# Loading and multiplying the second-last expert's w2 ahead of the last expert's w1

## The chip, the core and the metric

The kernel runs on one core of one Trainium2 chip. The metric is the device time of one execution in microseconds (us), the median of several runs. A profile is one execution, recorded by the hardware; times inside it count from its first instruction. TensorE is called PE in the rows, VectorE DVE, ScalarE ACT, GpSimd POOL and SyncE SP.

## What is computed

One decoder layer over 512 tokens of width 1024: a token mixer, then a mixture of 32 experts of which each token uses four, then a last norm. Only the experts matter here:

```python
def clamped_swiglu(hu):
    x_glu, x_lin = hu[..., :D_FF], hu[..., D_FF:]
    x_glu = jnp.minimum(x_glu, SWIGLU_LIMIT)
    x_lin = jnp.clip(x_lin, -SWIGLU_LIMIT, SWIGLU_LIMIT)
    return x_glu * jax.nn.sigmoid(SWIGLU_ALPHA * x_glu) * (x_lin + 1.0)
...
    def expert_block(args):
        xb, e = args
        act = clamped_swiglu(xb @ w1[e] + b1[e])
        return act @ w2[e] + b2[e]
```

Each token's output is the sum of its four experts' rows, weighted by the router's gates and added to the residual; the last norm follows. All data is float32. w1 of one expert is 8 MB, w2 is 4 MB.

## The kernel before

**Experts.** After the mixer the experts run one after the other, in an order that the kernel sorts by their token counts (place 0 to 31; "expert 31" below is the one in the last place). Each place has a fixed size, B (big: 64 rows, and 32 more handled as a second part, with more matmuls) or S (small: 64 rows); `KINDS` (line 50) lists them. Places 25, 26, 28 and 30 are big; 27, 29 and 31 are small.

**The ring of weights.** All weights of the experts are read once, by SP, in loads of two slots (2 MB). A ring of 18 slots (`RING`) holds them. Each expert has 12 slot numbers (`PER`): 8 of w1 and 4 of w2. `w1_slot` and `w2_slot` (lines 331 to 337) give the numbers; number n lies in ring slot n % 18. Numbers count upward in the order of use: w1 of expert i, then w2 of expert i-1. The matmuls add 6 to the semaphore `slot_used` per slot, and SP waits for `slot_used` to be high enough before it loads number n over n-18 (`wait_free`, line 448; `load`, line 452). The last two loads, w2 of expert 31, follow at line 493. `arrived` (line 339) holds what TensorE waits for at each slot.

**TensorE.** `compute(i)` (line 952) does: w1 of expert i (`first_product`, with the biases in `w1_bias`); the transposes of the rows of expert i+1 (`turn_block`); a wait until ScalarE has taken result i-2 out of PSUM (`y_ready`); w2 of expert i-1 (`second_product`) into PSUM bank `B_Y`; and the transposes of the activations of expert i (`turn_act_of`). After the loop comes w2 of expert 31, into the banks of w1 (`B_GLU`). `second_product` needs the transposed activations in SBUF (`actT_ready`), which ScalarE copies there. In the rows w1 matmuls are lines 888 and 895, w2 matmuls 914 and 920, biases 781, 784, 901 and 904, transposes 846.

**VectorE** clamps the two halves of w1's result, multiplies and writes the activation (`elementwise`, line 1404; lines 1373 to 1395). **ScalarE** in `evacuate(i)` (line 1702) takes result i-2 out of PSUM with the gates as scale (`result`, lines 1690 and 1691), copies the transposed activations of expert i-1 and the transposed rows of expert i+1 (line 1662 and 1664), and computes the sigmoid of expert i (line 1685). **GpSimd** (`move`, line 1902) fetches rows and scatters result i-2 to DRAM with one indirect DMA, two for a big expert (lines 1864 and 1867).

**The end.** Each token's four rows lie sorted by the place of their expert, so the first set of rows (one row per token) can only hold results of experts up to 28, the second up to 29, the third up to 30. SP loads set k once these scatters have landed (`y_out`) and once w1 of expert 31 is used up (line 509), because the rows go into ring slots 6 to 13. A set is four loads of 0.5 MB. VectorE adds each to the residual (line 1428). The fourth set waits for all scatters (`all_scattered`); then come the adds, the squares (line 1733) and the norm (line 1450), and the output is stored.

```python
                for k in range(TOPK - 1):
                    sp.wait_ge(slot_used, USES * (w1_slot(E - 1, KT - 1) + 1))
                    for b in range(2):
                        sp.wait_ge(y_out[b], scatters(b, E - TOPK + k))
                    load_row(k)
```

Of the kernel before, what the change touches and what calls it, by code (L numbers as in the profile page):

```python
# [18 lines left out]
KT = D // P  # L19
# [9 lines left out]
E = 32  # L29
# [3 lines left out]
W2_SLOTS = 4  # L33
W2_K = KT // W2_SLOTS
PER = KT + W2_SLOTS
RING = 18
RING_B = 4
ROWS_AT = 6
USES = 6
# [11 lines left out]
BIG = [kind == "B" for kind in KINDS]  # L51
# [28 lines left out]
def layer_kernel(nc, x, g_mix, w_in, conv_w, sinks, g_attn_out, g_conv_out, w_out,  # L80
                 g_ffn, w_router, b_router, w1, b1, w2, b2, g_final, out):
    ctx = ExitStack()
    with ctx:
# [7 lines left out]
        def sem(name):  # L91
            return ctx.enter_context(nc.semaphore(name))
# [161 lines left out]
        def ring(r, n=1):  # L254

            if r < PER:
                return ring_a[:, r:r + n, :]
            if r < PER + RING_B:
                return ring_b[:, r - PER:r - PER + n, :]
            return ring_c[:, r - PER - RING_B:r - PER - RING_B + n, :]  # L260
# [9 lines left out]
        def width(view, big):  # L270

            return view[:, 0:HALF * KT + (QUARTER * KT if big else 0)]

        B_GLU, B_BOTH, B_LIN, B_Y, B_T = 0, 1, 2, 4, 6
        ps_glu = ps[:, B_GLU:B_BOTH + 1, :].rearrange("p b n -> p (b n)")


# [5 lines left out]
        slot_in = {r: sem(f"slot_in{r}") for r in range(0, RING, 2)}  # L283
# [33 lines left out]
        slot_used, slot_ready = sem("slot_used"), sem("slot_ready")  # L317
# [12 lines left out]

        def w1_slot(i, k):

            return i * PER - W2_SLOTS + k if i else k

        def w2_slot(i, k):

            return (i + 1) * PER + W2_SLOTS + k if i < E - 1 else E * PER - W2_SLOTS + k

        arrived = {}
        landed = [0] * RING  # L340
        for i in range(E + 1):
            firsts = [(w1_slot(i, k), 2) for k in range(0, KT, 2)] if i < E else []
            firsts += [(w2_slot(i - 1, k), 2) for k in range(0, W2_SLOTS, 2)] if i else []
            for n, width_n in firsts:
                landed[n % RING] += 16
                for m in range(n, n + width_n):
                    arrived[m] = slot_in[n % RING], landed[n % RING]
        assert sorted(arrived) == list(range(E * PER))

        def spare_slot(c):  # L350

# [10 lines left out]
        def scatters(parity, upto):  # L362

            return 16 * sum(1 + BIG[i] for i in range(parity, upto + 1, 2))
# [24 lines left out]
        def _(sp):  # L389
# [48 lines left out]
            def load_w1(e, k, r):  # L438

                src = w1[0, e].rearrange("(s p j) n -> p s (j n)", p=P, j=2)  # L440
                sp.dma_start(ring(r, 2).rearrange("p j n -> p (j n)"), src[:, k // 2, :]).then_inc(slot_in[r], 16)

            def load_w2(e, k, r):

                src = w2[0, e].rearrange("(s p j) n -> p s (j n)", p=P, j=2 * W2_K)
                sp.dma_start(ring(r, 2).rearrange("p j n -> p (j n)"), src[:, k // 2, :]).then_inc(slot_in[r], 16)

            def wait_free(n):

                sp.wait_ge(slot_used, USES * (n - RING + 1))  # L450

            def load(i, _parity):

                if i == 2:
                    sp.wait_ge(order_ready, 1)
                ids.append(sp.value_load(order_row[0:1, i:i + 1], min_val=0, max_val=E - 1))
                for k in range(0, KT, 2):
                    n = w1_slot(i, k)
                    wait_free(n + 1)
                    load_w1(ids[i], k, n % RING)  # L460
                for k in range(0, W2_SLOTS, 2):
                    n = w2_slot(i - 1, k)
                    wait_free(n + 1)
                    load_w2(ids[i - 1], k, n % RING)

            ids = [0, 1]

# [20 lines left out]
            for k in range(2, W2_SLOTS, 2):  # L488
                wait_free(w2_slot(0, k) + 1)
                load_w2(0, k, w2_slot(0, k) % RING)  # L490
            for i in range(2, E):
                load(i, i % 2)
            for k in range(0, W2_SLOTS, 2):
                n = w2_slot(E - 1, k)
                wait_free(n + 1)
                load_w2(ids[E - 1], k, n % RING)

            y_dram_v = y_dram.rearrange("(t p k) n -> k p t n", p=P, k=TOPK)

            def load_row(k):  # L500

                for t in range(TB):
                    sp.dma_start(y_rows(k, t), y_dram_v[k][:, t, :]).then_inc(yrow_in[k][t], 16)

            n_ovf = overflow_count(sp)
            with sp.If(n_ovf < 1):

                for k in range(TOPK - 1):
                    sp.wait_ge(slot_used, USES * (w1_slot(E - 1, KT - 1) + 1))
                    for b in range(2):  # L510
                        sp.wait_ge(y_out[b], scatters(b, E - TOPK + k))
                    load_row(k)
# [26 lines left out]
        def _(pe):  # L539
# [237 lines left out]
            def w1_bias(big, parity):  # L777

                for b, at in ((B_GLU, 0), (B_LIN, FF)):
                    for half in range(2):  # L780
                        mm(ps[half * HALF:(half + 1) * HALF, b, :], bias_sel[:, parity, half * HALF:(half + 1) * HALF],
                           bias_split[:, at + half * 512:at + (half + 1) * 512], start=True, stop=False)
                for q in range(4 if big else 0):
                    mm(ps[q * QUARTER:(q + 1) * QUARTER, B_BOTH, :], bias_sel[:, parity, q * QUARTER:(q + 1) * QUARTER],
                       quarter_cols(bias_split[:, 0:2 * FF], q),
                       start=True, stop=False, tile_position=(0, q * QUARTER))
# [148 lines left out]
            def first_product(i, parity):  # L935

                if i:
                    pe.wait_ge(cur_ready, i + 1)
                    pe.wait_ge(glu_ready, i)
                    pe.wait_ge(lin_ready, i)  # L940
                    w1_bias(BIG[i], parity)
                pe.wait_ge(rows_ready, 2 * (i + 1))
                w1_product(BIG[i], parity, lambda k: (w1_slot(i, k) % RING, *arrived[w1_slot(i, k)]),
                           x_of_lines if i < PICKED else x_of_parts,
                           amid=(third_sums, lambda: turn_act_of(0))[i] if i < 2 else None)

            def second_product(i, parity, bank):

                pe.wait_ge(actT_ready, 2 * (i + 1))
                w2_product(BIG[i], parity, lambda k: (w2_slot(i, k) % RING, *arrived[w2_slot(i, k)]), bank)  # L950

            def compute(i, parity):
                first_product(i, parity)
                if i < E - 1:
                    turn_block(i + 1)
                if i:
                    if i >= 2:
                        pe.wait_ge(y_ready, i - 1)
                    else:
                        pe.wait_ge(ovf_ready, 1)  # L960
                    second_product(i - 1, 1 - parity, B_Y)
                    turn_act_of(i)

            turn_block(0)
            expert_blocks(compute)
            pe.wait_ge(lin_ready, E)
            second_product(E - 1, 1, B_GLU)

            def overflow(o, i):
                pe.wait_ge(rows_ovf, (o + 1) * 32)  # L970
# [491 lines left out]
        def _(act):  # L1462
# [203 lines left out]
            def turned_rows(i, big):  # L1666

                act.wait_ge(rows_turned, i + 1)
                if isinstance(i, int) and i < PICKED:
                    for b in range(2):  # L1670
                        a.activation(rowsT[:, 4 * b:4 * b + 4, :], ps[:, B_T + b, 0:4 * MANY].rearrange("p (k t) -> p k t", k=4), ACT.Copy).then_inc(rows_ready, 1)  # L1671
                else:
                    turned(blockT, big, rows_ready)
# [6 lines left out]
            def sigmoid(i, big):  # L1680

                act.wait_ge(glu_ready, i + 1)
                if not (isinstance(i, int) and i == 0):
                    act.wait_ge(actv_ready, i)
                a.activation(width(sig, big), width(glu_c, big), ACT.Sigmoid, scale=ALPHA).then_inc(sig_ready, 1)  # L1685
# [7 lines left out]
            def result(i, parity, bank):  # L1693

                act.wait_ge(slot_used, USES * (w2_slot(i, W2_SLOTS - 1) + 1))
                if i == 0:
                    act.wait_ge(slots_ready, 1)
                elif i >= 2:
                    act.wait_ge(y_out[parity], scatters(parity, i - 2))
                gated(BIG[i], parity, bank, slots[:, 0:2, i, :])  # L1700

            def evacuate(i, parity):
                if i >= 2:
                    result(i - 2, parity, B_Y)
                if i:
                    turned_act(i - 1, BIG[i - 1])
                if i < E - 1:
                    turned_rows(i + 1, BIG[i + 1])
                sigmoid(i, BIG[i])

            act.wait_ge(h2_stored, 16 * TB)
            turned_rows(0, BIG[0])
            expert_blocks(evacuate)
            turned_act(E - 1, BIG[E - 1])
            result(E - 2, 0, B_Y)
            result(E - 1, 1, B_GLU)

            def overflow(o, i):
                turned_rows(i, True)
# [253 lines left out]
```

## Time and profile before

| | us |
|---|---|
| median of 3 runs | 1226.74 |
| lowest and highest run | 1225.46, 1228.3 |
| span of the profiled execution, first to last instruction | 1226.3 |
| TensorE busy | 1162.8 (95%) |
| VectorE, ScalarE, GpSimd busy | 308.3, 191.5, 172.8 |
| moved by DMA | 454.40 MB, mean 371 GB/s |

A busy share is a mean over the whole span; what limits a stretch is read from the waits in that stretch. The rows of a timeline give the start, the time from there to the end of the merged instructions, and in brackets the idle time just before them with what ended it. A load's time to landing runs from its issue by SP or GpSimd to the last part of its completion. Of the profiled execution only the span is known; it is 0.4 us under the median.

### The profile page before, as it was taken

The page shows a single profiled execution, that of the slowest core. Times are in us where ns is not written, and L with a number is a line of the kernel's source. Part 1 is how long each engine was busy: PE and PEld are TensorE (multiplying, and loading weights), DVE is VectorE, ACT ScalarE, POOL GpSimd, SP SyncE. Part 2 cuts the span into 40 slices and gives each one's busy share as a digit, 9 for nine tenths or more (in the row PEclk, how much of TensorE's full clock was granted, in tenths as well). Part 3 has the DMA queues.
Part 4 walks back from the last instruction along what each step waited for, and adds up shares of the span by engine and source line. Part 5 has one row for each costly group of instructions (what it writes and reads, how often), then busy time and mean ns, then how long its engine had stood idle before and what let it go on. Part 6 is the DMA issues. An engine that isn't in the chain of part 4 may idle for free. (4 is left out here: it accounts for less than half of the span.)

```text
span 1226.3 us, 16482 instructions
## 1 busy us (share of the span) xinstructions
PE 1162.8 (95%) x7056; PEld 482.0 (39%) x7056; DVE 308.3 (25%) x492; ACT 191.5 (16%) x379; POOL 172.8 (14%) x250
## 2 busy tenths in 40 slices
PE   5999999999999999999999999999999999999980
PEld 4777787333333333333333333333333333333320
DVE  4677757422111010101101010110101011010117
ACT  4453522010110101001000000110000011000002
POOL 6000100331201111110111111011111101111000
PEclk9999999799999999999999999999999999999995
DMA  9500675899999999999999999999999999999996
GB/s 338 149 1 1 213 307 187 302 364 423 424 428 426 426 426 427 425 424 428 425 425 426 426 427 423 428 426 426 426 427 424 427 427 425 425 426 424 427 379 235
DMA packets 51180, 454.40 MB, mean 371 GB/s; under 512 B 13076, under 2 KB 13348, under 8 KB 26432
## 3 DMA queue, kind: packets, MB, share of 16 engines
q1 hardware_dynamic: 42864, 434.16, 85.4%
q0 software_dynamic: 7664, 17.05, 3.7%
q10 hardware_dynamic: 576, 2.10, 0.4%
q8 instruction: 58, 0.95, 0.3%
q14 instruction: 18, 0.15, 0.0%
HBM read 442.73 MB, written 15.12 MB: 373 GB/s over the span
## 5 line engine op out<-in xcount | busy, mean ns | idle before, releaser
L888 PE MATMUL ps<-ring_a,blockT 128*64 128x512 f32 x1216 | 268.5, 594 | 5.2 <-DMA ring_a<-in_w 5.2
L1373 DVE TENSOR_SCALAR glu_c<-ps 128x768 f32<-128x768 f32 (+1 forms) x32 | 26.9, 841 | 790.6 <-PE ps L895 497.5
L914 PE MATMUL ps<-ring_a,actT 128*64 128x512 f32 x688 | 155.1, 595 | 0.5 <-DMA ring_a<-in_w 0.5
L888 PEld LDWEIGHTS ps<-ring_a,blockT 128*64 128x64 f32 x1216 | 84.2, 137 | 177.3 <-issue 162.8
L888 PE MATMUL ps<-ring_b,blockT 128*64 128x512 f32 x480 | 107.5, 595 | 5.9 <-DMA ring_b<-in_w 5.9
L1662 ACT ACTIVATE blockT<-ps 128x512 f32<-128x512 f32 x29 | 17.3, 597 | 547.2 <-PE ps L846 547.2
L1848 POOL DMA_INDIRECT scores<-h_rows,slots x29 | 30.6, 1055 | 492.2 <-PE ps L846 491.3
L914 PEld LDWEIGHTS ps<-ring_a,actT 128*64 128x64 f32 x688 | 47.2, 136 | 87.3 <-issue 84.2
L895 PE MATMUL ps<-ring_a,blockT 128*32 128x512 f32 x672 | 80.0, 615 | 0.0
L1864 POOL DMA_INDIRECT expert_rows<-normed,slots x32 | 33.4, 1043 | 270.5 <-ACT normed L1691 270.2
L888 PEld LDWEIGHTS ps<-ring_b,blockT 128*64 128x64 f32 x480 | 32.8, 137 | 74.2 <-issue 63.0
L920 PE MATMUL ps<-ring_a,actT 128*32 128x256 f32 x736 | 44.5, 382 | 0.0
L561 PE MATMUL ps<-xnT_hi,ring_r 128*128 128x512 f32 x144 | 39.9, 423 | 4.3 <-ACT ring_r L1492 2.2
L1395 DVE TENSOR_TENSOR glu_c<-lin_c,sig 128x512 f32<-128x512 f32 (+1 forms) x50 | 42.9, 915 | 3.4 <-ACT sig L1685 2.8
L895 PEld LDWEIGHTS ps<-ring_a,blockT 128*32 128x32 f32 x672 | 19.2, 108 | 57.9 <-issue 57.9
L914 PE MATMUL ps<-ring_c,actT 128*64 128x512 f32 x176 | 39.9, 596 | 0.8 <-DMA ring_c<-in_w 0.8
L888 PE MATMUL ps<-ring_a,rowsT 128*64 128x512 f32 x160 | 36.8, 616 | 1.0 <-ACT rowsT L1671 1.0
L888 PE MATMUL ps<-ring_c,blockT 128*64 128x512 f32 x160 | 36.1, 593 | 0.5 <-DMA ring_c<-in_w 0.5
L914 PE MATMUL ps<-ring_b,actT 128*64 128x512 f32 x160 | 36.4, 596 | 0.0
L565 PE MATMUL ps<-xnT_lo,ring_r 128*128 128x512 f32 x144 | 36.2, 394 | 0.0
L1690 ACT ACTIVATE normed<-ps,slots 128x256 f32<-128x256 f32 x18 | 8.5, 473 | 173.5 <-PE ps L920 173.5
L568 PE MATMUL ps<-xnT_hi,ring_r 128*128 128x512 f32 x144 | 35.6, 389 | 0.0
(318 smaller groups left out, 1162.3 us busy)
## 6 DMA issues: line engine op xcount, KB each, us to landing
ring_a<-in_w SPq DMA_DIRECT2D x129, 2048.0 KB, 31.0
ring_b<-in_w SPq DMA_DIRECT2D x42, 2048.0 KB, 33.5
ring_c<-in_w SPq DMA_DIRECT2D x21, 2048.0 KB, 34.6
ring<-in_w_in SPq DMA_DIRECT2D x12, 768.0 KB, 18.1
ring_a<-expert_rows SPq DMA_DIRECT2D x12, 512.0 KB, 17.9
X<-in_x SPq DMA_DIRECT2D x8, 512.0 KB, 6.4
ring<-in_w_out SPq DMA_DIRECT2D x8, 512.0 KB, 4.6
h_rows<-normed ACTq DMA_DIRECT2D x4, 512.0 KB, 3.4
```

What stands on the lines that cost most here:

```text
L561: mm(ps[:, bank, :], high[:, k, :], xnT_hi[:, k, :], start=(k == 0), stop=False)
L565: mm(ps[:, bank, :], high[:, k, :], xnT_lo[:, :, k, :], start=False, stop=False)
L568: ins = mm(ps[:, bank, :], low[:, k, :], xnT_hi[:, k, :], start=False, stop=(k == KT - 1))
L888: ins = mm(ps[half * HALF:(half + 1) * HALF, b, :], x_of(k)[0], ring(r)[:, 0, at + half * 512:at + (half + 1) * 512], start=False, stop=(k ...
L895: mm(ps[q * QUARTER:(q + 1) * QUARTER, B_BOTH, :], x_of(k)[1], quarter_cols(w, q), start=False, stop=(k == KT - 1), tile_position=(0, q * ...
L914: ins = mm(ps[half * HALF:(half + 1) * HALF, bank, :], actT[:, s % 2 * W2_K + j, s // 2 * HALF:(s // 2 + 1) * HALF], ring(r)[:, 0, j * D + ...
L920: ins = mm(ps[q * QUARTER:(q + 1) * QUARTER, bank + 1, 0:256], actT[:, 4 + j, s * QUARTER:(s + 1) * QUARTER], ring(slot(s)[0])[:, 0, j * D ...
L1373: v.tensor_scalar(width(glu_c, big), width(ps_glu, big), LIMIT, None, ALU.min).then_inc(glu_ready, 1)
L1395: ins = v.tensor_tensor(turned.rearrange("p (k q) -> p q k", k=n), a_in.rearrange("p (q k) -> p q k", k=n), b_in.rearrange("p (q k) -> p q ...
L1662: a.activation(out[:, 0:4, :], ps[:, B_T, :].rearrange("p (c t) -> p c t", c=4), ACT.Copy).then_inc(done, 1 if big else 2)
L1848: g.indirect_dma_start(gathered[:, 0:512], None, h2_halves, bass.IndirectOffsetOnAxis(lists[:, HALVES, 0:1], 0), bounds_check=last_half_to ...
L1864: g.indirect_dma_start(y_halves, bass.IndirectOffsetOnAxis(slots[:, HALVES, i, 0:1], 0), gated_y[:, parity, 0:512], None, bounds_check=las ...
```

## The change

It does three things. First, w2 of expert 30 gets the slot numbers 368 to 371 and w1 of expert 31 the numbers 372 to 379 (before: w1 368 to 375, w2 376 to 379); SP loads and TensorE multiplies in that order, and TensorE transposes the activations of expert 31 after its w1, with no w2 between. ScalarE takes result 29 and result 30 out of PSUM after copying the activations of expert 30 and before the last sigmoid. Second, the result of expert 29 goes into PSUM bank 3, so that w2 of expert 30 need not wait for it. Third, row set k waits until its own ring slots are used for the last time (numbers 367, 369 and 371) in place of the whole of w1 of expert 31.

```diff
-        B_GLU, B_BOTH, B_LIN, B_Y, B_T = 0, 1, 2, 4, 6
+        B_GLU, B_BOTH, B_LIN, B_FREE, B_Y, B_T = 0, 1, 2, 3, 4, 6
+        def y_bank(i):
+            return {E - 3: B_FREE, E - 1: B_GLU}.get(i, B_Y)
...
         def w1_slot(i, k):
+            if i == E - 1:
+                return i * PER + k
             return i * PER - W2_SLOTS + k if i else k
         def w2_slot(i, k):
-            return (i + 1) * PER + W2_SLOTS + k if i < E - 1 else E * PER - W2_SLOTS + k
+            return (i + 1) * PER + W2_SLOTS + k if i < E - 2 else (i + 1) * PER - W2_SLOTS + k
...
+        def last_in(r):
+            return E * PER - 1 - (E * PER - 1 - r) % RING
...
-            for i in range(2, E):
-                load(i, i % 2)
-            for k in range(0, W2_SLOTS, 2):
-                n = w2_slot(E - 1, k)
-                wait_free(n + 1)
-                load_w2(ids[E - 1], k, n % RING)
+            for i in range(2, E - 1):
+                all_of_w1(i)
+                all_of_w2(i - 1)
+            all_of_w2(E - 2)
+            all_of_w1(E - 1)
+            all_of_w2(E - 1)
...
-                    sp.wait_ge(slot_used, USES * (w1_slot(E - 1, KT - 1) + 1))
+                    sp.wait_ge(slot_used, USES * (last_in(ROWS_AT + 2 * k + 1) + 1))
...
             def compute(i, parity):
+                if i == E - 1:
+                    second_product(i - 1, 1 - parity, B_Y)
                 first_product(i, parity)
                 if i < E - 1:
                     turn_block(i + 1)
-                if i:
+                if 0 < i < E - 1:
                     if i >= 2:
                         pe.wait_ge(y_ready, i - 1)
                     else:
                         pe.wait_ge(ovf_ready, 1)
-                    second_product(i - 1, 1 - parity, B_Y)
+                    second_product(i - 1, 1 - parity, y_bank(i - 1))
+                if i:
                     turn_act_of(i)
...
             def evacuate(i, parity):
-                if i >= 2:
-                    result(i - 2, parity, B_Y)
+                if 2 <= i < E - 1:
+                    result(i - 2, parity, y_bank(i - 2))
                 if i:
                     turned_act(i - 1, BIG[i - 1])
                 if i < E - 1:
                     turned_rows(i + 1, BIG[i + 1])
+                else:
+                    result(i - 2, parity, y_bank(i - 2))
+                    result(i - 1, 1 - parity, y_bank(i - 1))
                 sigmoid(i, BIG[i])
...
-            result(E - 2, 0, B_Y)
-            result(E - 1, 1, B_GLU)
+            result(E - 1, 1, y_bank(E - 1))
```

`all_of_w1(i)` and `all_of_w2(i)` are the two halves of the old `load`.

## Rows read from the trace of the kernel before

**Rows 1.** Windows: stretch, length, busy us per engine, granted clock, DMA share, GB/s.

```profile
1100.00:1168.00 68.00, 63.54 (x384) 20.92 (x380) 7.42 (x10) 5.82 (x11) 4.63 (x6) 1.00 1.01 426
1194.00:1200.00 6.00, 3.60 (x18) 1.15 (x14) 5.21 (x5) 2.10 (x3) 1.39 (x1) 0.99 0.32 123
```

**Rows 2.** Timeline of TensorE, 1151 to the end: start, us, what, idle before.

```profile
1151.06 7.03 PE L914 MATMUL ps<-ring_a,actT 128*64 128x512 f32 x32
1158.02 0.87 PE L846 MATMUL ps<-ident,glu_c 128*128 128x128 f32 x6
...
1168.16 3.65 PE L888 MATMUL ps<-ring_b,blockT 128*64 128x512 f32 x16 [1.84 <-DMA ring_b<-in_w]
1173.07 3.65 PE L888 MATMUL ps<-ring_b,blockT 128*64 128x512 f32 x16 [1.25 <-DMA ring_b<-in_w]
...
1177.94 3.65 PE L914 MATMUL ps<-ring_c,actT 128*64 128x512 f32 x16 [0.77 <-DMA ring_c<-in_w]
...
1188.83 0.66 PE L846 MATMUL ps<-ident,glu_c 128*128 128x128 f32 x4
1190.33 0.41 PE L901 MATMUL ps<-bias_split,bias_sel 96*64 96x512 bf16 x2 [0.84 <-ACT actT L1662]
1190.54 7.06 PE L914 MATMUL ps<-ring_a,actT 128*64 128x512 f32 x32
```

**Rows 3.** The chain that ended last, two of its pieces: start, us, what.

```profile
1198.62 1.67 DMA expert_rows<-normed,slots
...
1207.98 4.04 DMA ring_b<-expert_rows
```

**Rows 4.** Landing of single loads: weights issued 1122.14, 1148.77, 1154.87; first row load, 1176.79.

```profile
DMA to landing us min/median/max: 40.5/40.5/40.5
...
DMA to landing us min/median/max: 34.0/34.0/34.0
...
DMA to landing us min/median/max: 37.8/37.8/37.8
...
DMA to landing us min/median/max: 17.1/17.1/17.1
```

**Rows 5.** Timeline of ScalarE: end of expert 30's copy, and expert 31's copy.

```profile
1159.43 0.38 ACT L1664 ACTIVATE actT<-ps 128x256 f32<-128x256 f32 x1
...
1189.59 0.60 ACT L1662 ACTIVATE actT<-ps 128x512 f32<-128x512 f32 x1 [11.43 <-PE ps L846]
```

**Rows 6.** DMA queues, 1192 to 1199.2, GpSimd's queue: packets, MB, share.

```profile
q0 software_dynamic: 128, 0.26, 9.4%
```

**Rows 7.** Timeline of GpSimd: the scatter of expert 29.

```profile
1159.60 0.99 POOL L1864 DMA_INDIRECT expert_rows<-normed,slots  x1 [7.99 <-ACT normed L1691]
```

**Rows 8.** Timeline of VectorE: expert 31's activation, third set's and fourth set's adds.

```profile
1176.80 0.69 DVE L1373 TENSOR_SCALAR glu_c<-ps 128x512 f32<-128x512 f32 x1 [21.86 <-PE ps L888]
...
1178.92 1.06 DVE L1395 TENSOR_TENSOR glu_c<-lin_c,sig 128x512 f32<-128x512 f32 x1
...
1205.24 4.92 DVE L1428 TENSOR_TENSOR X<-X,ring_a 128x1024 f32<-128x1024 f32 x4 [0.69 <-DMA ring_a<-expert_rows]
1212.10 2.53 DVE L1428 TENSOR_TENSOR X<-X,ring_b 128x1024 f32<-128x1024 f32 x2 [1.94 <-DMA ring_b<-expert_rows]
```

**Rows 9.** TensorE's timeline early in the kernel, and one window there (columns as rows 1).

```profile
50.54 1.98 PE L561 MATMUL ps<-xnT_hi,ring_r 128*128 128x512 f32 x8
...
59.89 3.66 PE L561 MATMUL ps<-xnT_hi,ring_r 128*128 128x512 f32 x8 [2.07 <-DVEq L1094]
...
60.00:63.00 3.00, 3.00 (x7) 2.37 (x8) 2.95 (x4) 3.00 (x4) 0.00 (x0) 0.50 0.02 5
```

**Rows 10.** Timeline of SP: the row loads of the first three sets.

```profile
1176.79 25.14 SPq L503 DMA_DIRECT2D ring_a<-expert_rows  x12
```

**Rows 11.** Landing of single scatters (line 1864): issued 1198.62, and 1191.40.

```profile
DMA to landing us min/median/max: 7.9/7.9/7.9
...
DMA to landing us min/median/max: 3.3/3.3/3.3
```

More of the change, by code:

```diff
@@ L331, in w1_slot @@
         def w1_slot(i, k):
+            if i == E - 1:
+                return i * PER + k
             return i * PER - W2_SLOTS + k if i else k
         def w2_slot(i, k):
-            return (i + 1) * PER + W2_SLOTS + k if i < E - 1 else E * PER - W2_SLOTS + k
+            return (i + 1) * PER + W2_SLOTS + k if i < E - 2 else (i + 1) * PER - W2_SLOTS + k
         arrived = {}
         landed = [0] * RING
[L341 to L348, printed above, removed]
+        for n in range(0, E * PER, 2):
+            landed[n % RING] += 16
+            for m in range(n, n + 2):
+                arrived[m] = slot_in[n % RING], landed[n % RING]
+        assert sorted(arrived) == sorted([w1_slot(i, k) for i in range(E) for k in range(KT)] + [w2_slot(i, k) for i in range(E) for k in range(W2_SLOTS)])
+        assert not BIG[E - 3] and not BIG[E - 1]
+        def last_in(r):
+            return E * PER - 1 - (E * PER - 1 - r) % RING
         def spare_slot(c):
@@ L450, in wait_free, with all_of_w1 @@
                 sp.wait_ge(slot_used, USES * (n - RING + 1))
-            def load(i, _parity):
+            def all_of_w1(i):
                 if i == 2:
@@ L460, in load, with all_of_w2 @@
                     load_w1(ids[i], k, n % RING)
+            def all_of_w2(i):
                 for k in range(0, W2_SLOTS, 2):
-                    n = w2_slot(i - 1, k)
+                    n = w2_slot(i, k)
                     wait_free(n + 1)
-                    load_w2(ids[i - 1], k, n % RING)
+                    load_w2(ids[i], k, n % RING)
             ids = [0, 1]
@@ L966, in _ @@
             pe.wait_ge(lin_ready, E)
-            second_product(E - 1, 1, B_GLU)
+            second_product(E - 1, 1, y_bank(E - 1))
             def overflow(o, i):
```

## The prediction

> **What bounds the kernel now.** I read the page first, then the windows of the last 130 us, then the chain of waits, and last the timeline of the stretch that the change reorders. The page has TensorE busy for 95% of the span (the table above), but that is not the limit near the end: from 1100 to 1168 the DMA engines are fully occupied (share 1.01, 426 GB/s), while TensorE has 63.54 of 68 us of work [rows 1]. Expert weights arrive as a stream of 2 MB loads, one per 4.9 us; TensorE starts three of its last pieces at 1168.16, 1173.07 and 1177.94, each after a wait for DMA [rows 2]. After the stream ends the chain is serial: w2 of expert 31 from 1190.54 for 7.06 us, so to 1197.60 [rows 2], then its scatter at 1198.62, then the loading of the fourth set of expert rows at 1207.98 [rows 3], then the last adds and norms, to 1226.3. So the tail takes 1226.3 - 1197.6 = 28.7 us after TensorE's last matmul, and what moves that matmul moves the end.
>
> **What stays.** The slot numbers still count upward in the order in which TensorE uses them, each load is still 2 MB, and SP still waits for the same counts. The last weight load is issued at 1154.87 (start of the landing in [rows 4]), when TensorE is in w2 of expert 29, which the change leaves in its place (1151.06 to 1158.02 [rows 2]). So up to 1158.02 I take both kernels as equal. The loads also land at the same times; only their contents change places: the loads landing by 1162.6 (the second of them: 1122.14 + 40.5) were the first two of w1 of expert 31 and are now w2 of expert 30, and the landings at 1168.1, 1173.0, 1177.9 and 1182.8 (1148.77 + 34.0) now all belong to w1 of expert 31. w2 of expert 31 still lands at 1187.8 and 1192.7 (1154.87 + 37.8) [rows 4]. The expert number, read into a register before w1, is read four instructions later: nothing.
>
> **TensorE's new order, step by step.**
> - At 1158.02 the activations of expert 30 are transposed (0.87 us) and copied by ScalarE, which ends at 1159.43 + 0.38 = 1159.81 [rows 2, 5]. So far w1 of expert 31 covered this. Now TensorE waits, about 1.0 us. With the biases, about 0.5 us (a small expert's take 0.41 [rows 2]), w2 of expert 30 starts at 1160.5. Both of its loads are there (the second landed at 1162.6, needed at 1165.9). It takes 1188.83 - 1177.94 = 10.9 us [rows 2] and ends at 1171.4.
> - w1 of expert 31: biases again 0.5 us, then 16 matmuls per load at 7.03 / 2 = 3.52 us [rows 2]. Three loads last to 1182.5; the fourth lands at 1182.8 or later, so DMA sets it.
> - The scatter of expert 30 used to be issued at 1191.4, beside the end of the weights. Now it goes about 1172.6, ahead of the last three landings, and takes its share of the DMA engines. Its second part moved most of 0.26 MB [rows 6], 0.6 us at 426 GB/s. The scatter of expert 29, issued at 1159.60, bears this out: the landings around its 8 us are 1162.6 and 1168.1, 5.5 us apart in place of 4.9 [rows 2, 4, 7]. So the fourth load lands at 1183.4, and w1 ends 3.65 us later [rows 2], at 1187.1.
> - Now the exposed chain. VectorE needs from 1176.72 (end of w1) to 1179.98, 3.26 us, for the clamps, the product and the activation [rows 8]; ScalarE's sigmoid lies within. Another 0.1 us is the step to TensorE. From the start of the transposes (1188.83) to the first w2 matmul (1190.54) are 1.71 us [rows 2], ScalarE's copy at 1189.59 included [rows 5]. Before, w2 of expert 30 lay over VectorE's part; now nothing does. 1187.1 + 3.26 + 0.1 + 1.71 = 1192.2.
> - w2 of expert 31 takes 7.06 us, to 1199.2; its second load (1193.3 with the scatter's 0.6) is there in time. That is 1.6 us later than 1197.6. What the order gains, the removed waits of 1.84, 1.25 and 0.77 us, it pays back in the 1.0 us, in a smaller wait before the fourth load, and in an uncovered chain of 5.1 us.
> - **The clock.** Before w2 of expert 31 TensorE now stands idle 3.4 us, transposes for 0.66 us, and is idle again for 1.0 us. In this trace the granted clock fell to 0.50 (1.2 GHz) after an idle of 2.07 us, and the eight matmuls that followed at 59.89 took 3.66 us where eight of the same line took 1.98 at 50.54, at 2.4 GHz; from 60 to 63 the clock was 0.50 [rows 9]. It did not fall after the idles of 1.84 and 1.25 us [rows 2]. An idle of 3.4 us is longer than the one that cost the clock, so I take that price, 3.66 - 1.98 = 1.7 us. The bounds are 0 (it holds, or recovers within the idle) and 7.1 us (all of w2 at half speed).
>
> The Trainium skill (TensorE: Matmul & The Clock Gate, section "HAM oscillation — how this bites in real kernels") tells of a kernel whose waits for DMA let the clock fall, so that each group of matmuls behind a wait starts slow. By that rule the 1.7 us belongs in the sum, by the idles of 1.84 us alone it would not; the fall at 59.89 agrees with it, and no run here yet shows it for this wait.
>
> **The row loads.** The first set now needs only w2 of expert 29 (1158.0); the second needs the first half of w2 of expert 30 (1165.9) and the scatter of 29; the third needs the scatter of 30 (about 1181). SP issued twelve of them from 1176.79 [rows 10]. They go behind weights that are all issued, in the same queue, and there they wait: a load issued at 1176.79 landed 17.1 us later, at 1193.9 [rows 4], just behind the last weights. I therefore give the earlier issue nothing. SP may stand in an issue for longer, but behind it waits only the fourth set, which needs the last scatter. Nor is there anything to win from an earlier third set: VectorE is through with it at 1205.24 + 4.92 = 1210.2, and then waits for the fourth, at 1212.10 [rows 8]. On ScalarE the copy of the transposed activations moves ahead of the result of 29, whose scatter goes about 1.6 us later; its readers wait for the weights anyway. The result of 30 precedes the last sigmoid, 16 us early. PSUM bank 3 and the dropped wait for the result cost nothing.
>
> **Sum.** 1.6 + 1.7 = 3.3 us, with the last scatter at its old length: 7.9 us from issue to landing [rows 11]. On the profiled execution, 1226.3 + 3.3 = 1229.6. Its span is 0.4 us under the median of the runs, 1226.74, which lies within their spread of 2.8 us; on the median, 1230.0.
>
> **Rivals.**
> - *The clock holds.* Then only the order counts: +1.6, 1228.3. For it: idles of up to 1.84 us passed, and the transposes split the new idle. Against: the fall after 2.07 us. This one is not slower by what can be measured.
> - *A quiet queue at the end.* With all twelve row loads issued early, DMA engines that run ahead (share 0.32 from 1194 to 1200 [rows 1]) could have them fetched when the last scatter is issued, and it could land in 3.3 us, as one at 1191.4 did, instead of 7.9 [rows 11]: -4.6 us. It decides if the rows are through before about 1203. With the clock holding, 1226.74 + 1.6 - 4.6 = 1223.7; with the fall, 1225.4, no change. Against it: in the same queue the slower engines have twelve row loads of 1.23 us (0.5 MB at 426 GB/s) behind 1193.3, so to 1208.
> - *The queue keeps no order.* If the first two sets, issued from 1158 on, were served ahead of the last weights, 4.2 MB, or 9.8 us, would delay w2 of expert 31: its second load at 1203.1, its second half 3.5 us, so 1206.6 in place of 1197.6: +9.0, 1235.7. Against it: eight row loads were issued from 1176.79 on, and the last weights still landed at 1192.7, at the old pace.
>
> **How the numbers follow.** Forecast, the clock falls: 0.52; it holds: 0.30; quiet queue: 0.09; no order: 0.06; the rest for what I miss. About 0.2%, 2.45 us, is what a measurement can tell from no change. The forecast's 3.3 lies only 0.9 us above that, and a fifth of it falls below: slower 0.41 from it, 0.06 from the holding clock's upper end, 0.06 from the third rival, so 0.53; same 0.11 from it, 0.24 from the holding clock and 0.03 from the quiet queue, so 0.38; faster 0.09, the quiet queue's other part and what I miss. The likeliest case alone spans 1228.3 to 1232.8 (the clock's price 0 to 4.5 us); the range goes down to 1225.8, through the holding clock and most of the quiet queue, and leaves out 1235.7.
>
> **What would show it.** Right: the four loads of w1 of expert 31 end TensorE's waits about 1168 to 1183; w1 ends about 1187; then 5 us without matmuls but for the transposes; a granted clock under 1 in w2's first microseconds; the scatter of 31 at about 1202. Wrong: w2 of expert 31 starting before 1190.5, row loads landing before 1193, or a last scatter much under 7.9 us.

## The result and the profile after

The changed kernel takes 1230.34 us in the median, the kernel before 1227.79 us in runs on the same chips: 2.55 us more, ratio 1.0020 with a 95% interval of 1.0011 to 1.0028. The profiled execution spans 1228.5 us, 2.2 more than before. One of the nine runs of the changed kernel took 3049.2 us and is not in the ratio; without it the median is 1230.2 us. The forecast was 3.3 us more; it held in sign and roughly in size, but two of its terms were off in opposite directions.

Timeline of TensorE in the changed kernel, to its end (lines have moved: w1 is line 900, w2 926 and 932, transposes 858):

```profile
1158.25 0.87 PE L858 MATMUL ps<-ident,glu_c 128*128 128x128 f32 x6
1160.08 0.41 PE L913 MATMUL ps<-bias_split,bias_sel 96*64 96x512 bf16 x2 [0.96 <-ACT actT L1679]
...
1160.64 3.65 PE L926 MATMUL ps<-ring_a,actT 128*64 128x512 f32 x16
...
1169.67 1.93 PE L932 MATMUL ps<-ring_a,actT 128*32 128x256 f32 x32
1171.54 0.62 PE L793 MATMUL ps<-bias_split,bias_sel 96*64 96x512 bf16 x4
1171.99 7.04 PE L900 MATMUL ps<-ring_b,blockT 128*64 128x512 f32 x32
...
1183.51 3.65 PE L900 MATMUL ps<-ring_a,blockT 128*64 128x512 f32 x16 [1.05 <-DMA ring_a<-in_w]
1190.45 1.11 PE L858 MATMUL ps<-ident,glu_c 128*128 128x128 f32 x4 [3.28 <-DVE glu_c L1410]
1192.40 0.64 PE L913 MATMUL ps<-bias_split,bias_sel 96*64 96x512 bf16 x2 [0.84 <-ACT actT L1677]
1192.80 8.94 PE L926 MATMUL ps<-ring_a,actT 128*64 128x512 f32 x32
```

Against [rows 2]: the three waits for loads of 1.84, 1.25 and 0.77 us have become one, of 1.05 us, before the last load of w1 of expert 31. New are the wait for ScalarE's copy (0.96 us) and the wait of 3.28 us for VectorE, with no matmuls of TensorE to cover it. After it the transposes take 1.11 us in place of 0.66 and w2 of expert 31 takes 8.94 in place of 7.06. TensorE ends at 1201.74, 4.1 us later than before. Since w2 of expert 29 already ended 0.23 us later here (1158.25 against 1158.02), 3.9 us arose in this stretch.

Windows of the changed kernel (columns as rows 1):

```profile
1188.00:1192.00 4.00, 1.11 (x4) 0.71 (x4) 2.26 (x3) 0.93 (x2) 0.00 (x0) 0.72 0.88 349
1192.00:1196.00 4.00, 3.60 (x10) 1.30 (x12) 1.39 (x2) 0.26 (x1) 0.00 (x0) 0.50 1.00 400
1196.00:1200.00 4.00, 4.00 (x20) 1.48 (x18) 3.80 (x4) 0.00 (x0) 0.00 (x0) 0.92 0.79 309
1200.00:1204.00 4.00, 1.75 (x10) 0.31 (x5) 3.94 (x4) 1.95 (x2) 1.23 (x1) 1.00 0.33 135
1204.00:1208.00 4.00, 0.00 (x0) 0.00 (x0) 3.92 (x4) 0.22 (x2) 0.12 (x1) 0.86 0.32 123
```

The granted clock falls inside the idle time (0.72, then 0.50, which is 1.2 GHz) and is back at 1.00 (2.4 GHz) only late in w2. In the last two of these windows, which hold most of the last scatter, the DMA engines are busy for 0.33 and 0.32 of the time. In the kernel before, whose last scatter ran from 1198.62 to about 1206.5, they were busier:

```profile
1200.00:1204.00 4.00, 0.00 (x0) 0.00 (x0) 3.91 (x4) 0.07 (x1) 0.29 (x1) 0.50 0.92 289
```

The changed kernel's row loads were not through either: VectorE waited for the last load of the third set until 1208.79, so some of it was landing nearly as long as the scatter.

```profile
1208.79 1.23 DVE L1443 TENSOR_TENSOR X<-X,ring_a 128x1024 f32<-128x1024 f32 x1 [0.51 <-DMA ring_a<-expert_rows]
```

The chain that ended last in the changed kernel, three of its pieces, and the landing time of the last scatter, from a view of that line alone:

```profile
1202.77 1.35 DMA expert_rows<-normed,slots
1204.12 4.89 issue
...
1210.38 3.80 DMA ring_b<-expert_rows
```

```profile
DMA to landing us min/median/max: 6.2/6.2/6.2
```

The last scatter lands 6.2 us after its issue, before 7.9 [rows 11]. The chain splits this in two: GpSimd's own instruction (1.35 us, before 1.67 [rows 3]) and the time from its end until GpSimd goes on, which the chain calls issue (4.89 us). Before, that second piece was:

```profile
1200.29 6.33 issue
```

From TensorE's last matmul to the end of the span are 1228.5 - 1201.74 = 26.8 us, before 28.7. So of the 3.9 us about 2 are given back behind TensorE, and 2.2 of the 4.1 stay.

The loads landed in their order of issue. The fourth load of w1 of expert 31, the last weight load and the first row load of the changed kernel were issued at 1149.00, 1155.09 and 1158.38; their landings, each from a view of that load alone:

```profile
DMA to landing us min/median/max: 34.5/34.5/34.5
...
DMA to landing us min/median/max: 38.2/38.2/38.2
...
DMA to landing us min/median/max: 36.2/36.2/36.2
```

That is 1183.5, 1193.3 and 1194.6: the row load, issued 18 us earlier than before, still lands just behind the last weights. The load of 1122.35 landed at 1162.6 (40.3 us), so the fourth load of w1 came 20.9 us after it; before, the same two landings were 20.2 us apart [rows 4]. The 0.7 us is the scatter of expert 30, which now goes ahead of it: in the other profiles below that have this order and show both landings, they are 20.7 to 20.9 us apart, and in all profiles in which that scatter goes later 20.1 to 20.2.

### The profile page after: what moved, and what is told of

The parts are those of the page before. It is cut to its first block and busy times, and to the rows that moved or that the text cites. A ratio compares the mean times of both kernels' runs of the same rounds, so it can differ in the third digit from the quotient of the medians.

```text
span 1228.5 us, 16481 instructions
## 1 busy us (share of the span) xinstructions
PE 1165.3 (95%) x7056; PEld 482.8 (39%) x7056; DVE 308.2 (25%) x492; ACT 191.7 (16%) x379; POOL 172.8 (14%) x250
## 5 line engine op out<-in xcount | busy, mean ns | idle before, releaser
L900 PE MATMUL ps<-ring_a,blockT 128*64 128x512 f32 x1200 | 265.2, 594 | 7.1 <-DMA ring_a<-in_w 7.1
L926 PE MATMUL ps<-ring_a,actT 128*64 128x512 f32 x704 | 160.6, 601 | 0.0
L900 PE MATMUL ps<-ring_c,blockT 128*64 128x512 f32 x176 | 39.7, 593 | 0.4 <-DMA ring_c<-in_w 0.4
L926 PE MATMUL ps<-ring_c,actT 128*64 128x512 f32 x160 | 36.3, 595 | 0.0
```

The lines of the kernel that those rows point to most:

```text
L900: ins = mm(ps[half * HALF:(half + 1) * HALF, b, :], x_of(k)[0], ring(r)[:, 0, at + half * 512:at + (half + 1) * 512], start=False, stop=(k ...
L926: ins = mm(ps[half * HALF:(half + 1) * HALF, bank, :], actT[:, s % 2 * W2_K + j, s // 2 * HALF:(s // 2 + 1) * HALF], ring(r)[:, 0, j * D + ...
```

## The experiments

Each kernel was compared with the kernel before on the same chip. "Tail" is the time from TensorE's last matmul to the end of the span.

**The order without the early row loads.**

```diff
-                    sp.wait_ge(slot_used, USES * (last_in(ROWS_AT + 2 * k + 1) + 1))
+                    sp.wait_ge(slot_used, USES * (w1_slot(E - 1, KT - 1) + 1))
```

> The order of the change with the old wait of the row loads (all of w1 of expert 31). In all theories TensorE is as in the changed kernel: w1 of expert 31 ends near 1187, w2 of expert 31 about 4 us later than before. Theory (the early row loads empty the DMA queue before the last scatter): the row loads are issued from about 1187, the last scatter takes about 7.9 us to land again, and the tail from TensorE's last matmul to the end is about 28.5 us in place of 26.8, so 1.7 us slower than the changed kernel, 1.0033 of before. Rival (the early loads are worth nothing; the tail is shorter because the scatter of expert 30 no longer goes at the end and the third set need not wait for it): tail 26.8, 1.002 of before, as the changed kernel.

Measured 1.0020 (1.0011 to 1.0029), the same as the whole change. In its profile the rows are issued from 1186.04, the last scatter takes 6.8 us and the tail is 27.4 us. Its two pieces in the chain:

```profile
1201.50 1.98 DMA expert_rows<-normed,slots
1203.48 4.90 issue
```

Behind GpSimd's instruction the scatter takes as long as in the changed kernel (4.90 against 4.89 us); the 0.6 us more lie in that instruction. So the theory of the early row loads falls, and the order is the whole change in time. (Bank 3 for the result of expert 29 belongs to this order here and was not tried by itself.)

**The row loads without the order.**

```diff
-                    sp.wait_ge(slot_used, USES * (w1_slot(E - 1, KT - 1) + 1))
+                    sp.wait_ge(slot_used, USES * (last_in(ROWS_AT + 2 * k + 1) + 1))
```

> The old order, with each row set waiting only for its own ring slots. Theory: no change, 0.999 to 1.001 of before. The third set still waits for the scatter of expert 30 at about 1199, rows stay behind the weights in the queue, and nothing but the fourth set is on the path to the end. Rival (early issue of the first two sets alone quiets the queue): the last scatter lands 1 to 2 us sooner, 0.9985 of before. Second rival (rows overtake weights): the last weights land later than 1192.7 and the kernel is several us slower.

Measured 0.9997 (0.9987 to 1.0008): no change. The first row load was issued at 1158.2 and landed at 1194.1, the last weights landed at 1192.9, and the last scatter took 7.9 us, as before. So early row loads neither help nor hurt by more than about 0.1%.

**The gap filled.** The changed kernel with matmuls whose result nobody reads.

```diff
+                if i == E - 1:
+                    pe.wait_ge(y_ready, i - 1)
+                    keep_busy(14)
                 if i:
                     turn_act_of(i)
```

> The changed kernel with 14 more matmuls of 0.22 us into an idle PSUM bank, placed in TensorE's idle time between w1 and the transposes of expert 31. Theory (the clock costs 2.3 us of the slowdown): the granted clock stays 1.00 to the end of w2 of expert 31, which takes 7.06 us again in place of 8.94, the transposes 0.66 in place of 1.11; TensorE ends about 1199.4, and the kernel is 2.3 us faster than the changed one, so 1.000 of before. Rival (the low clock costs nothing, since something else ends last, or the filler delays the transposes): 1.002 of before.

Measured 1.0007 (0.9997 to 1.0017), 1.6 us less than the change. These two intervals overlap; against the order alone, run beside it on the same chip, the medians are 1.8 us apart (1227.84 and 1229.64), clear of the runs' scatter. Its timeline of TensorE:

```profile
1156.30 0.87 PE L858 MATMUL ps<-ident,glu_c 128*128 128x128 f32 x6
...
1182.05 3.65 PE L900 MATMUL ps<-ring_a,blockT 128*64 128x512 f32 x16 [1.54 <-DMA ring_a<-in_w]
1185.64 3.19 PE L753 MATMUL ps<-bias_split,bias_sel 96*128 96x512 bf16 x14
1188.99 0.66 PE L858 MATMUL ps<-ident,glu_c 128*128 128x128 f32 x4 [0.16 <-DVE glu_c L1413]
1190.49 0.41 PE L913 MATMUL ps<-bias_split,bias_sel 96*64 96x512 bf16 x2 [0.84 <-ACT actT L1680]
1190.71 7.06 PE L926 MATMUL ps<-ring_a,actT 128*64 128x512 f32 x32
```

The granted clock is 1.00 throughout, and the transposes, the biases and w2 have their old lengths. From the arrival of the last w1 load to the end of w2 it takes 1197.77 - 1182.05 = 15.7 us, in the changed kernel 1201.74 - 1183.51 = 18.2: the clock costs 2.5 us on TensorE. With the clock held, the order costs (1197.77 - 1156.30) - (1197.60 - 1158.02) = 1.9 us, counted from the end of w2 of expert 29. (Counted so, the change costs 3.9 us, so the clock 2.0: in this profile the last load of w1 came later, after a wait of 1.54 us in place of 1.05.) Not all of the 2.5 us reaches the end: its tail is 1225.8 - 1197.77 = 28.0 us, 1.2 longer than that of the changed kernel, and the last scatter takes 7.4 us in place of 6.2. Here TensorE ended earlier, so the last scatter started earlier, at 1198.78 in place of 1202.77, among more row loads.

**What the last scatter competes with.** First, the kernel before with the third row set held until the last scatter has landed; second, the changed kernel with all three early sets held so.

```diff
+                    if k == 2:
+                        sp.wait_ge(all_scattered, 1)
                     load_row(k)
...
+                    sp.wait_ge(all_scattered, 1)
                     load_row(k)
```

> The kernel before, with the third row set held until the last scatter has landed; the first two sets as before. VectorE still adds rows beside the last scatter, but the third set's four loads are out of the DMA queue. Theory (the last scatter's length is set by the row loads still queued on the slower DMA engines): issue to landing falls from 7.9 to between 5 and 6.5 us. Rival (its length is GpSimd's own work, or VectorE's adds beside it): it stays at 7.5 to 8. In both the kernel itself is 3 to 5 us slower, since eight adds then follow the last scatter in place of four.

> The changed kernel with all three early row sets held until the last scatter has landed, so that neither row loads nor VectorE's adds run beside it. Theory: issue to landing falls from 6.2 to 3.5 to 5 us. Rival (6.2 is what GpSimd needs without any competition): it stays near 6. The kernel is 9 to 13 us slower in both, as twelve more adds and loads follow.

One run each: 1231.39 us and 1241.32 us (before: 1227.84), 3.6 and 13.5 us slower, the second a little over what was expected. The landing of the last scatter, first kernel and second:

```profile
DMA to landing us min/median/max: 5.3/5.3/5.3
```

```profile
DMA to landing us min/median/max: 2.7/2.7/2.7
```

So 2.7 us is the scatter by itself, less than expected, 5.3 us is the scatter beside the rest of the first two sets and VectorE's adds, and 7.9 us with the third set issued beside it. GpSimd's own instruction is the smaller part of that: 0.97 us in the second kernel, 1.71 in the first, 1.67 in the kernel before. Since the first kernel still had VectorE's adds, and the second had neither adds nor row loads, the step from 5.3 to 2.7 is not divided between the two.

The Trainium skill (DMA: Bandwidth & Descriptors, section "Anatomy of one DMA — SWDGE (gpsimd) path") gives such a DMA a fixed part of about 2.0 us and its bytes at 436 GB/s. For the 0.19 MB that GpSimd's queue moved in the second kernel's stretch that is an estimate of 2.4 us by the page; the 2.7 us measured there agrees within 0.3 us, the 7.9 us beside row loads does not come out of it.

**The third set put back beside the last scatter.** In the changed kernel the third set is issued from 1188 to 1193, some 10 us ahead of the last scatter; before, it was issued from 1199.3, beside it.

```diff
+                    if k == 2:
+                        sp.wait_ge(y_ready, E)
                     load_row(k)
```

> The changed kernel, with the third row set issued only when ScalarE has taken out the result of expert 31, so beside the last scatter as in the kernel before, and no longer 10 us ahead of it. Theory (the tail was 1.9 us shorter because the third set went ahead of the last scatter and no longer beside it): the last scatter takes about 7.9 us again, the tail is 28.5 us, and the kernel comes to 1.0033 to 1.0036 of before. Rival (the shorter tail comes only from the last scatter starting later, when the first two sets are through): 6.2 us, 1.002 as the changed kernel.

Measured 1.0047 (1.0033 to 1.0061), clear of the change's 1.0011 to 1.0028 and above the 1.0033 to 1.0036 that was expected. Its profile: third set, last scatter, its landing, and a window (columns as rows 1):

```profile
1201.87 2.10 SPq L515 DMA_DIRECT2D ring_a<-expert_rows  x4
```

```profile
1202.05 1.40 POOL L1883 DMA_INDIRECT expert_rows<-normed,slots  x1 [27.12 <-ACT normed L1708]
```

```profile
DMA to landing us min/median/max: 7.5/7.5/7.5
```

```profile
1204.00:1208.00 4.00, 0.00 (x0) 0.00 (x0) 1.23 (x1) 0.00 (x0) 0.00 (x0) 0.76 0.90 323
```

The scatter takes 7.5 us, 6.22 of them behind GpSimd's instruction, and the tail is 28.3 us again. So the changed kernel gained behind TensorE because its third set, set free by the earlier scatter of expert 30, was issued before the last scatter and not beside it: what was left of it then kept the DMA engines busy for 0.32 of the time and not for 0.90.

It takes the later start too. In the gap-filled kernel the third set also went early, but the last scatter started 4.0 us sooner, and took 6.13 us behind GpSimd's instruction. What the scatter waits for on the engines is not shown, and their mean busy share does not tell it: 0.36 to 0.39 in the first 4 us of that scatter, hardly more than in the changed kernel, while with the order alone the engines were busy for 0.99 of the scatter's first 2 us and it took 4.90. The size is not settled either: the tail of this profile is 1.5 us longer than the change's, while the times differ by 2 us (medians) to 3 us (ratios).

**A cover for the chain.** Half of w2 of expert 30 (one load) goes ahead of w1 of expert 31, the other half behind it; the slot numbers, SP's order and ScalarE's order follow.

```diff
                 if i == E - 1:
-                    second_product(i - 1, 1 - parity, B_Y)
+                    second_product(i - 1, 1 - parity, B_Y, (0,))
                 first_product(i, parity)
+                if i == E - 1:
+                    second_product(i - 1, 1 - parity, B_Y, (1,))
```

> The changed kernel, but only the first half of w2 of expert 30 (one load) goes before w1 of expert 31, the second half after it, to cover VectorE's chain. Theory: w1 of expert 31 ends at 1177.9 + 3.7 = 1181.6, the second half of w2 of expert 30 runs from 1182.8 to 1188.3 over VectorE's 3.3 us, w2 of expert 31 starts about 1190.1 at the full clock and ends at 1197.1, 0.5 us earlier than before. The tail is 28.7 us if the third set's wait for the scatter of expert 30 (landing near 1197) matters, 27 if not: 0.998 to 1.000 of before, 2.5 to 4 us faster than the changed kernel. Rival (the cover is not what was lost): no better than 1.002.

> The version with half of w2 of expert 30 after w1 of expert 31, a second time, to narrow its interval: 0.9992 again by the theory that TensorE then ends 0.8 us earlier than before and half or more of it reaches the end; 1.000 or more if the first measurement was chance.

Measured 0.9992 (0.9981 to 1.0003) and 0.9992 (0.9984 to 1.0001): 3.4 us faster than the change, and 0.9 and 1.0 us in the medians under the kernel before, with intervals that just reach 1. The first profile:

```profile
1177.58 3.65 PE L903 MATMUL ps<-ring_c,blockT 128*64 128x512 f32 x16 [0.85 <-DMA ring_c<-in_w]
1182.58 3.65 PE L929 MATMUL ps<-ring_a,actT 128*64 128x512 f32 x16 [1.34 <-DMA ring_a<-in_w]
...
1189.52 0.41 PE L916 MATMUL ps<-bias_split,bias_sel 96*64 96x512 bf16 x2 [0.84 <-ACT actT L1682]
1189.73 7.06 PE L929 MATMUL ps<-ring_a,actT 128*64 128x512 f32 x32
```

w2 of expert 31 starts at 1189.73 and ends at 1196.79, at the full clock, 0.8 us earlier than before; in the second profile, whose loads landed 0.7 us later, it ends at 1197.46. From the landing of the last load of w2 of expert 30 that is 14.2 us both times, before 14.8 (from 1182.8 to 1197.60). The cover, and with it the clock, was what had been lost. In both profiles the third set is again issued beside the last scatter, since the scatter of expert 30 is late again; the last scatter takes 7.1 and 5.9 us. The second is as short as the changed kernel's, so the claim above, that the third set costs time beside the last scatter, rests on the measured 1.0047 more than on any one landing.

**The cover, and the transposes inside it.** The transposes of expert 31 stand between the two parts of the second half, and ScalarE copies them into SBUF that w1 no longer needs, so that w2 of expert 31 follows at once.

```diff
-                    second_product(i - 1, 1 - parity, B_Y, (1,))
+                    second_product(i - 1, 1 - parity, B_Y, (1,), amid=lambda: turn_act_of(i))
...
-            second_product(E - 1, 1, y_bank(E - 1))
+            second_product(E - 1, 1, y_bank(E - 1), src=blockT)
```

> The same with the transposes of expert 31's activations placed inside the second half of w2 of expert 30, and their copy in SBUF that w1 no longer needs, so that w2 of expert 31 follows without a wait. Theory: TensorE's 0.84 us wait and the 0.66 us of transposes leave the path, w2 of expert 31 starts near 1188.9 in place of 1189.7 and ends 0.8 us earlier, about 3.6 us after the last load has landed, which is as early as the load allows. If half of that is given back by the last scatter, 0.9989 of before; if all of it, 0.9992; if none, 0.9985.

> The version with half of w2 of expert 30 after w1 and the early transposes, a second time: 0.9987 again if it beats the kernel before, 1.000 if the first measurement was chance.

Measured 0.9987 (0.9978 to 0.9996) and 0.9994 (0.9985 to 1.0004). In the first profile w2 of expert 31 ends 13.35 us after the arrival of the last load of w2 of expert 30 (1183.73 to 1197.08), without the early transposes 14.21 us (1182.58 to 1196.79); yet its last scatter takes 7.9 us and its tail is 28.7 us, where the version without had 27.9 and 27.4. This version has the lowest medians against the kernel before, about 1.2 us under it both times, with one interval clear of 1 and one not; it is not told apart from the version without the early transposes.

The early transposes alone, in the kernel before:

```diff
-                    second_product(i - 1, 1 - parity, B_Y)
-                    turn_act_of(i)
+                    second_product(i - 1, 1 - parity, B_Y, amid=(lambda: turn_act_of(i)) if i == E - 1 else None)
+                    if i < E - 1:
+                        turn_act_of(i)
...
-            second_product(E - 1, 1, B_GLU)
+            second_product(E - 1, 1, B_GLU, src=blockT)
```

> The kernel before with nothing but the early transposes: those of expert 31's activations lie inside the second half of w2 of expert 30, their copy in the SBUF that w1 no longer needs. If the gain of the best version comes from the half placed after w1, this one gives less: w2 of expert 31 starts near 1189.8 in place of 1190.5, ends near 1196.9, and half or more of the 0.7 us reaches the end: 0.9995. If the early transposes are all of it, 0.9987.

Measured 0.9999 (0.9990 to 1.0009). w2 of expert 31 starts at 1189.56 in its profile, but nothing reaches the end that the times could tell; the 0.9995 that was expected lies within the interval.

## Why the prediction was right

The path, the waits and the sign were right; the small distance in size is in part luck, since two errors cancelled. The level is luck as well: the forecast of 1230.0 us stands on a median before of 1226.74, and beside the changed kernel the kernel before took 1227.79.

- **The same up to 1158, the same landings, only other contents:** right. The profile differs by 0.23 us at 1158, and the last weight load lands at 1193.3, forecast 1193.3.
- **The scatter of expert 30 ahead of the last weights, 0.6 us:** right, 0.7 us.
- **The order, 1.6 us:** measured with the clock held, 1.9 us. w1 of expert 31 ends at 1187.16, forecast 1187.1; the exposed wait is 3.28 us and then the transposes and the copy, as worked out.
- **The clock, 1.7 us:** the fall came, with 0.50 granted from 1192 to 1196. The Trainium skill (TensorE: Matmul & The Clock Gate, section "HAM oscillation — how this bites in real kernels") tells of waits for DMA in which the clock falls, so that the matmuls behind them start slow; this trace agrees, though its wait is for VectorE. The price was too low, 2.0 to 2.5 us: the row at 59.89 priced eight matmuls, while here the transposes (0.45 us), the biases and the first part of w2 (1.9 us) ran at the low clock. That row was also weaker ground than it looked. After the wait of 3.28 us the clock fell in all four profiles that have one, but at the early row it fell in eight of the thirteen; in the gap-filled kernel it stayed at 1.00 after the same wait of 2.07 us:

```profile
59.28 2.12 PE L573 MATMUL ps<-xnT_hi,ring_r 128*128 128x512 f32 x8 [2.07 <-DVEq L1112]
```

- **The row loads, worth nothing, behind the weights:** right. Alone they measure 0.9997, and issuing them late changes nothing.
- **The last scatter "at its old length":** this is the term that failed, and a short last scatter was among the signs of being wrong. It took 6.2 us in place of 7.9 and the tail shrank by 2 us. I had seen the quiet queue, but as a rival with the early issue as its cause, with all rows through by 1203, and a landing in 3.3 us. The argument against it, row loads until 1208, came true (1208.79), and the scatter was shorter all the same. What happened is smaller and has another cause, the order itself: it lets the third set go 10 us ahead of the last scatter, because the scatter of expert 30 does, and it lets the last scatter start 4.1 us later. Put back beside it, the third set costs 1.0047; with the early third set but the old start, the scatter takes 7.4 us.
- **The sum:** 1.9 + 2.0 to 2.5 on TensorE, less 2 behind it, gives 1.9 to 2.4, about the 2.2 us of the spans and the 2.55 of the medians. The forecast's 1.6 + 1.7 + 0 came to 3.3. The errors of the clock and the tail partly cancelled.

## What to carry to other kernels

When a stage is fed by a saturated stream of loads, moving work into its waits wins only what then remains uncovered at the end: look for what the moved work was covering, and leave enough of it there; here half was enough. Price a stage's end together with what the next transfer will meet in the DMA queues; here about half of what TensorE lost came back behind it, most of that in the last scatter, and by the profiles the early transposes lost there what they had won on TensorE. An idle time of TensorE ahead of its last product can cost twice: here the 3.28 us stood on the path, and the lower clock behind them took 2.0 to 2.5 us more.

## What the hardware showed that was not expected

The same small scatter takes 2.7 us alone, 5.3 us with the remainder of earlier row loads and VectorE's adds beside it, and 5.9 to 7.9 us over the eight profiles with newly issued row loads, though it moves only 0.19 MB. One kernel's two profiles gave 7.1 and 5.9 us, so a single landing is not good to better than a microsecond. GpSimd's instruction alone takes 0.97 us with no adds of VectorE beside it and 1.00 to 1.98 us with them.

At the end of a full stream the DMA engines are not busy evenly: from 1194 to 1200 the kernel before kept them busy for a share of 0.32 [rows 1], while a row load issued at 1183.41 landed only after 19.9 us, at 1203.3. That some of the 16 engines lag behind the others would explain it, but the rows give only their mean.
